# A decoder layer on eight cores: plain float32 matmuls with 128-column stationary weight blocks in place of split float32r products

## The chip, the cores and the metric

The program runs on the 8 NeuronCores of one Trainium2 chip, the same program on every core, without communication between them. The metric is the device time in microseconds of one execution, taken by the slowest core.

## The reference, cut to what matters

One decoder layer over 512 tokens of 1024 channels, all float32, then a final RMSNorm. `c` is one row of 1024 numbers.

```python
mod = silu(c) @ w_mod + b_mod                       # (1024) @ (1024 x 6144): six rows of 1024
shift_m, scale_m, gate_m, shift_f, scale_f, gate_f = split(mod, 6)
h = modulate(rms_norm(x, g_mix), shift_m, scale_m)
q, k, v, u, vs, gate_a, gate_s = split(h @ w_in)    # 512 columns each for q..vs, 1024 each for the gates
y_attn = attention(q, k, v) @ w_attn_br             # 8 heads of 64, causal here, over 512 tokens
y_sgu = (gelu(u) * (W_s @ rms_norm(gelu(vs), g_sgu) + b_s)) @ w_sgu_br    # W_s: 128 x 128 causal, per group
x = x + gate_m * ((sigmoid(gate_a) * y_attn + sigmoid(gate_s) * y_sgu) @ w_out)
h = modulate(rms_norm(x, g_ffn), shift_f, scale_f)
act, lin = split(causal_conv3(h @ w_up) , 2)        # 1024 x 5632, a depthwise convolution of width 3
x = x + gate_f * ((silu(act) * lin) @ w_down)       # 2816 x 1024
out = rms_norm(x, g_final)
```

The input factors that scale some vectors don't change the work.

## The kernel before

**Who computes what.** Each core owns 64 of the 512 tokens. It computes keys and values of all 512 tokens itself, and everything else for its own 64 tokens and two before them (the convolution's halo): `ROWS` = 66. The host rolls the tokens, so that all cores run one program. So each core reads every weight of the layer once: 118 tiles of 128 x 1024 float32 (512 KB each, `tiles`) and 48 such blocks of the transposed `w_mod` (`w_modT`).

**The order of the tiles.** T_KV: 8 tiles, each with one 128-row chunk of the weights of k and v. Then, in tiles that hold two chunks of 512 columns, T_Q (4), T_VS (4), T_U (4), T_GATES (16), T_BRANCH (8), T_OUT (8), T_UP (44, eleven groups of 4), T_DOWN (22). Every engine works through this order.

**How a product is made.** A float32 weight is split in two float32r parts, a rounded one (hi) and the rest (lo). For each tile ScalarE copies `raw` to `w_hi` (`round_to`, L413) and VectorE or GpSimd forms `w_lo` = `raw` - `w_hi` (`subtract_hi`, L324; GpSimd for the tiles in `POOL_TILES`, VectorE for the rest; VectorE also does the rounding of the tiles in `HI_BY_DVE`, L617). The activations are split in the same way (`h_hi`, `h_lo`; `part_hi`, `part_lo`; `g_hi`, `g_lo`). `product` (L900 to L902) then runs three matmuls: hi x hi, lo x hi, hi x lo. Outside the k projection the activations are the stationary operand (128 channels x 66 tokens) and 512 weight columns stream (256 in a part of T_DOWN), so the output has tokens on partitions. q, u, the merged branches and each group of the up projection are then turned back to channels on partitions by transposes (`turn`, L931). The norm of the second half is applied through a matmul with a scaled identity: `own` as the stationary operand (66 rows x 128 columns), `row_scale` as the moving one (66 columns), plain float32, 8 matmuls at L1101. Other plain float32 matmuls are the row of ones against `c` (L938), the sums of squares (L942), the scores (L994), the weighing of the values (L1009) and the gate rows (L1060).

**The six rows of `mod`.** VectorE multiplies and sums each `w_modT` block with silu(c) in one instruction (`sum_mod`, L626), 48 in all, 16 before and within the k/v stage and the rest spread over the tiles as `MODS_AFTER` says.

**Slots and queues.** `raw` has 9 slots, `w_hi` and `w_lo` 6, `mod_w` 6; from `WIDER` on there are 4 more of each of the first three, in space that attention has left. SP issues every DMA in program order: a tile waits until the lo part of the tile that held its slot is formed (`wait_lo` in `load_tile`, L341), a `w_modT` block until the sum has used its slot (L346). The order of work on ScalarE, VectorE and GpSimd is written out by hand: `round_to` and `split_to` with tile numbers stand between the other steps.

Of the kernel before, what the change touches and what calls it, by code (L numbers as in the profile page):

```python
# [25 lines left out]

T_KV = 0
T_Q = T_KV + KC
T_VS = T_Q + KC // 2
T_U = T_VS + KC // 2  # L40
T_GATES = T_U + KC // 2
T_BRANCH = T_GATES + 4 * KC // 2
T_OUT = T_BRANCH + 4 * WC // 2
T_UP = T_OUT + 2 * KC // 2
UP_GROUPS = 2 * D_FF // N
T_DOWN = T_UP + UP_GROUPS * KC // 2
TILES = T_DOWN + 2 * FC // 2
TILE = 2 * N
RAW_SLOTS, PART_SLOTS = 9, 6

MORE_SLOTS = 4
WIDER = T_OUT + 4
MOD_SLOTS = 6

DOWN_COLS = (slice(0, N), slice(N, N + N // 2), slice(N + N // 2, 2 * N))
UNIT = N // 2
DOWN_BANKS = (5, 7, 1)

T_DOWN_ENDS = (T_DOWN + FC // 2, T_DOWN + FC // 2 + -(-FC // 4), TILES)
HALVES = (slice(0, N), slice(N, 2 * N))  # L60

OWN_SQUARES, OWN_MEANS = (2, 5), (1, 3)
# [3 lines left out]
MODS_AFTER = {t: 1 for t in [*range(T_KV + 3, T_Q), T_Q, T_Q + 2, *range(T_VS, T_U), *range(T_U, T_U + 3),  # L66
                              *range(T_GATES + 1, T_BRANCH, 4), *range(T_BRANCH, T_UP - 4, 2), *range(T_UP + 1, T_UP + 2 * KC, 2)]}
LATE_MODS = iter([start + k for start in (GATE_M, SCALE_F, SHIFT_F, GATE_F) for k in range(KC)])

MODS = []  # L70
for t in range(TILES):
    MODS += [SCALE_M + t, SHIFT_M + t] if t < KC else []
    MODS += [next(LATE_MODS) for _ in range(MODS_AFTER.get(t, 0))]
assert len(MODS) == 6 * KC

POOL_TILES = {*range(T_Q), *range(T_Q + 1, TILES - 8, 2)}
HI_BY_DVE = {*range(T_UP + 3, T_DOWN + 8, 4)}


BY_DVE = 3  # L80

SGU_BANKS, ATTN_BANKS = (0, 1), (4, 6)

# [6 lines left out]
N_COLS = C_BCONV + 2 * FC  # L90

F32 = mybir.dt.float32
F32R = mybir.dt.float32r
# [4 lines left out]
def decoder_slice(nc, xT, cols_in, c_in, w_modT, tiles, w_near, w_far, keep_near, keep_far, keep_rows, b_tok, g_sgu, g_final,  # L98
                  mask_in, out):
    with ExitStack() as ctx:  # L100
# [3 lines left out]
        def held(scope):  # L104
            return lambda name, shape, dt=F32: scope.enter_context(nc.sbuf_tensor(name, shape, dt))

        sb = held(ctx)
        raw = sb("raw", [P, RAW_SLOTS, TILE])
        w_hi = sb("w_hi", [P, PART_SLOTS, TILE], F32R)
        w_lo = sb("w_lo", [P, PART_SLOTS, TILE], F32R)  # L110
# [1106 lines left out]
```

## Time and profile before

| | us |
|---|---|
| time, median of 3 runs | 363.34 (361.41 to 363.38) |
| profiled execution, slowest core (4), span from first to last instruction | 357.6 |
| the runs' median less that span (the profiled execution's own time isn't listed apart from the runs) | 5.7 |
| spans of the eight cores | 353.3 to 357.6 |

The profile records one execution. An engine's busy time says how long it had an instruction under way. A matmul shows as two rows, its weight load (PEld) and its stream (PE); a plain float32 matmul shows as two such pairs. The granted clock is 1.00 at the higher of TensorE's two levels (2.4 GHz) and 0.50 at the lower (1.2 GHz); the column starts with the first recorded change, at 30.2 us, and reads 1.00 before that whatever was granted. A mean duration of a matmul holds its latency, so a rate is read from the distance between starts, or from a merged piece of many.

### The profile page before, as it was taken

The page shows a single profiled execution, that of the slowest core. Times are in us where ns is not written, and L with a number is a line of the kernel's source. Part 1 is how long each engine was busy: PE and PEld are TensorE (multiplying, and loading weights), DVE is VectorE, ACT ScalarE, POOL GpSimd, SP SyncE. Part 2 cuts the span into 40 slices and gives each one's busy share as a digit, 9 for nine tenths or more (in the row PEclk, how much of TensorE's full clock was granted, in tenths as well). Part 3 has the DMA queues.
Part 4 walks back from the last instruction along what each step waited for, and adds up shares of the span by engine and source line. Part 5 has one row for each costly group of instructions (what it writes and reads, how often), then busy time and mean ns, then how long its engine had stood idle before and what let it go on. Part 6 is the DMA issues. An engine that isn't in the chain of part 4 may idle for free.

```text
span 357.6 us, 3694 instructions; the slowest of 8 cores (353.3 to 357.6 us)
## 1 busy us (share of the span) xinstructions
PE 273.9 (77%) x1216; PEld 170.7 (48%) x1216; DVE 312.5 (87%) x433; ACT 175.9 (49%) x276; POOL 188.1 (53%) x72
## 2 busy tenths in 40 slices
PE   4628796979985749999598739665799797777993
PEld 1206574657553325655364307332456454444692
DVE  2689888888992899979859976999999999999992
ACT  2641111115353774567256515555366675554762
POOL 0045664322287772628247910676656666655590
PEclk9999989989998978899899986999889899899898
DMA  7998567889999969997899996774667878888101
GB/s 184 313 325 261 164 179 218 251 247 319 341 338 352 302 186 319 302 345 239 312 329 326 317 350 208 250 251 140 235 235 253 279 252 282 293 280 252 54 0 31
DMA packets 25921, 90.38 MB, mean 253 GB/s; under 512 B 3176, under 2 KB 3304, under 8 KB 25901
## 3 DMA queue, kind: packets, MB, share of 16 engines
q1 hardware_dynamic: 25901, 90.13, 77.5%
q8 instruction: 10, 0.16, 0.2%
q14 instruction: 10, 0.08, 0.1%
HBM read 89.86 MB, written 0.26 MB: 252 GB/s over the span
## 4 chain that ended last, share of the span: by engine, by line
DVE 43%; PE 23%; issue 22%; POOL 9%; ACT 2%; POOLq 0%; ACTq 0%
DVE w_lo L324 12%; DVE w_lo_more L324 8%; PE bank L900 6%; POOL w_lo L324 6%; DVE mod_w L626 6%; PE bank L901 6%; PE bank L902 6%; DVE conv L841 5%; POOL x L396 3%; DVE g_lo L856 2%; DVE w_hi L617 1%; PE bank L994 1%; PE bank L1101 1%; PE bank L1009 1%; ACT h L447 1%
## 5 line engine op out<-in xcount | busy, mean ns | idle before, releaser
L324 POOL TENSOR_TENSOR w_lo<-raw,w_hi 128x1024 fp32r<-128x1024 f32 x41 | 120.1, 2937 | 128.8 <-ACT w_hi L413 102.9
L626 DVE CUSTOM_DVE_ANT_0 mod_w<-mod_w,c_act 128x1024 f32<-128x1024 f32 x48 | 85.1, 1792 | 1.8 <-DMA mod_w<-w_modT 1.8
L413 ACT CAST w_hi<-raw 128x1024 fp32r<-128x1024 f32 x72 | 72.8, 1045 | 11.4 <-DMA raw<-tiles 5.7
L324 DVE TENSOR_TENSOR w_lo<-raw,w_hi 128x1024 fp32r<-128x1024 f32 x35 | 60.7, 1736 | 0.4 <-ACT w_hi L413 0.4
L900 PE MATMUL bank<-w_hi,h_hi 128*128 128x512 f32 (+1 forms) x96 | 40.9, 426 | 12.5 <-POOL w_lo L324 6.7
L901 PE MATMUL bank<-w_hi,h_lo 128*128 128x512 f32 (+1 forms) x96 | 40.1, 418 | 0.0
L902 PE MATMUL bank<-w_lo,h_hi 128*128 128x512 f32 (+1 forms) x96 | 40.0, 416 | 0.0
L900 PE MATMUL bank<-w_hi,part_hi 128*66 128x512 f32 x64 | 28.0, 437 | 12.9 <-DVE w_lo L324 6.1
L447 ACT ACTIVATE h<-x,mod,gain 128x512 f32<-128x512 f32 x8 | 6.5, 814 | 49.4 <-issue 39.4
L900 PE MATMUL bank<-h_hi,w_hi 128*128 128x512 f32 x32 | 16.3, 508 | 18.3 <-DVE h_lo L676 18.3
L324 POOL TENSOR_TENSOR w_lo_more<-raw,w_hi_more 128x1024 fp32r<-128x1024 f32 x8 | 21.1, 2637 | 15.3 <-DVE w_hi_more L617 15.3
L900 PEld LDWEIGHTS bank<-w_hi,h_hi 128*128 128x128 f32 (+1 forms) x96 | 16.1, 167 | 24.4 <-issue 10.2
L901 PE MATMUL bank<-w_hi,part_lo 128*66 128x512 f32 x64 | 27.1, 423 | 0.0
L902 PE MATMUL bank<-w_lo,part_hi 128*66 128x512 f32 x64 | 26.7, 417 | 0.0
L900 PE MATMUL bank<-w_hi_more,part_hi 128*66 128x512 f32 x40 | 17.5, 437 | 9.8 <-DVE w_lo_more L324 6.4
L324 DVE TENSOR_TENSOR w_lo_more<-raw,w_hi_more 128x1024 fp32r<-128x1024 f32 x10 | 20.8, 2082 | 0.0
L900 PEld LDWEIGHTS bank<-w_hi,part_hi 128*66 128x66 f32 x64 | 9.4, 148 | 23.1 <-issue 10.2
L902 PEld LDWEIGHTS bank<-w_lo,h_hi 128*128 128x128 f32 (+1 forms) x96 | 16.1, 168 | 8.0 <-issue 1.6
L901 PEld LDWEIGHTS bank<-w_hi,h_lo 128*128 128x128 f32 (+1 forms) x96 | 16.1, 168 | 6.4 <-issue 1.4
L900 PEld LDWEIGHTS bank<-h_hi,w_hi 128*128 128x128 f32 x32 | 7.5, 234 | 24.4 <-DVE h_lo L676 14.4
L841 DVE SCALAR_TENSOR_TENSOR conv<-bank,cols,conv 128x64 f32<-128x64 f32 x88 | 18.8, 273 | 0.4
L324 POOL TENSOR_TENSOR w_lo<-raw_more,w_hi 128x1024 fp32r<-128x1024 f32 x5 | 12.0, 2404 | 12.2 <-DVE w_hi L617 12.2
(174 smaller groups left out, 596.6 us busy)
## 6 DMA issues: line engine op xcount, KB each, us to landing
raw<-tiles SPq DMA_DIRECT2D x94, 512.0 KB, 6.7
mod_w<-w_modT SPq DMA_DIRECT2D x48, 512.0 KB, 10.5
raw_more<-tiles SPq DMA_DIRECT2D x24, 512.0 KB, 6.6
x<-xT SPq DMA_DIRECT2D x4, 512.0 KB, 6.7
spatial<-w_near SPq DMA_DIRECT2D x1, 264.0 KB
out<-own SPq DMA_DIRECT2D x1, 256.0 KB, 3.0
spatial<-w_far SPq DMA_DIRECT2D x1, 132.0 KB
mask<-causal_mask SPq DMA_DIRECT2D x1, 132.0 KB
```

The lines of the kernel that those rows point to most:

```text
L324: return engine.tensor_tensor(lo_tile(t), raw_tile(t), hi_tile(t).bitcast(F32), ALU.subtract)
L396: pool.tensor_tensor(x[:, k], x[:, k], rstd[:], ALU.mult).then_inc(normed_by_pool, 1)
L413: act.copy(hi_tile(n), raw_tile(n)).then_inc(hi_by_act, 1)
L447: act.activation(h[:, k % 2], x[:, k], ACT.Identity, scale=gain[:, 0, k:k + 1], bias=mod[:, SHIFT_M + k:SHIFT_M + k + 1]).then_inc(h_summe ...
L617: dve.tensor_copy(hi_tile(n), raw_tile(n)).then_inc(hi_by_dve, 1)
L626: dve.tensor_tensor_reduce(w, w, c_act[:], 1.0, 0.0, ALU.mult, ALU.add, mod_sum[:, MODS[i]:MODS[i] + 1]) \
L841: ins = dve.scalar_tensor_tensor(out=conv[:, g % 3, j], in0=turned(2 + g % 2)[:, j, tap:tap + OWN], scalar=cols[:, at:at + 1], in1=conv[:, ...
L856: dve.tensor_tensor(g_lo[:, 2 * g:2 * g + 2, HALO:], glu[:, g % 2], g_hi[:, 2 * g:2 * g + 2, HALO:].bitcast(F32), ALU.subtract).then_inc(g ...
L900: pe.matmul(to, left_hi, right_hi, start=first, stop=False)
L901: pe.matmul(to, left_lo, right_hi, start=False, stop=False)
L902: return pe.matmul(to, left_hi, right_lo, start=False, stop=last)
L994: pe.matmul(bank[e][:ROWS], qT[rows, p], kT[rows, p], start=True, stop=True).then_inc(scores_done, 1)
```

## The change

- The split is gone: no `w_hi`, `w_lo`, `h_hi`, `h_lo`, `part_*`, `g_*`, no `round_to`, `split_to`, `subtract_hi`, `product`. Every product is one plain float32 `pe.matmul` on the weights as they landed.
- Outside k/v and vs the weights are the stationary operand, in blocks of 128 x 128, and the 66 tokens (64 in the down projection) stream. `dense` (L562 after the change) runs the 8 blocks of a tile, the host's `by_outputs` lays a tile out as 8 such blocks. All outputs have channels on partitions, so the transposes of q, u, merged and up go, the gates, norms and biases become per-partition columns, and the output is stored as (128, 8, 64).
- The sums of squares of the second and last norm are matmuls with ones (`sum_squares`, L705 after the change).
- One `ring` of 32 slots of 512 KB takes tiles and `w_modT` blocks in the order of `STREAM`: for each of the 8 k/v tiles two blocks and the tile, then 20 blocks, then 12 tiles each followed by a block, then the remaining tiles. A load waits until the item 32 places earlier is used.
- VectorE sums the blocks in four runs (16 within the k/v stage, then 24, 4, 4), all before `find_vs_mean`.
- GpSimd keeps the constants, one copy of the own tokens and 8 small multiplies at the end.

```diff
-RAW_SLOTS, PART_SLOTS = 9, 6
-MORE_SLOTS = 4
-MOD_SLOTS = 6
+SLOTS = 32
+EARLY_MODS, MIXED_TILES = 20, 12
+STREAM = []
+for k in range(KC):
+    STREAM += [("mod", 2 * k), ("mod", 2 * k + 1), ("tile", T_KV + k)]
+STREAM += [("mod", 2 * KC + n) for n in range(EARLY_MODS)]
+for n in range(MIXED_TILES):
+    STREAM += [("tile", T_Q + n), ("mod", 2 * KC + EARLY_MODS + n)]
+STREAM += [("tile", t) for t in range(T_Q + MIXED_TILES, TILES)]
...
+            def load(place):
+                kind, n = STREAM[place]
+                if place >= SLOTS:
+                    of, m = STREAM[place - SLOTS]
+                    sp.wait_ge(mod_used if of == "mod" else tile_done, m + 1)
+                source = w_modT[MODS[n]] if kind == "mod" else tiles[n]
+                sp.dma_start(ring[:, place % SLOTS], source).then_inc(landed[place % SLOTS], 16)
...
-            def product(to, left, right, first, last):
-                (left_hi, left_lo), (right_hi, right_lo) = left, right
-                pe.matmul(to, left_hi, right_hi, start=first, stop=False)
-                pe.matmul(to, left_lo, right_hi, start=False, stop=False)
-                return pe.matmul(to, left_hi, right_lo, start=False, stop=last)
+            def dense(to, t, first, blocks, moving):
+                for b in range(blocks):
+                    at = slice((first + b) * P, (first + b + 1) * P)
+                    ins = pe.matmul(to, tile_at(t)[:, at], moving(b), start=b == 0, stop=b == blocks - 1)
+                return ins
...
             for g in range(UP_GROUPS):
-                if g >= 2:
-                    pe.wait_ge(up_ready, g - 1)
-                project(bank[g % 2][:ROWS], of(part_hi, part_lo) if g else h2_part, T_UP + 4 * g, KC,
-                        lambda j: turn_up(g - 1) if g and j == 1 else None)
+                if g >= 4:
+                    pe.wait_ge(conv_done, g - 3)
+                for j in range(4):
+                    t = T_UP + 4 * g + j
+                    wait_landed(pe, ("tile", t))
+                    dense(turned(UP_BANKS[g % 4])[:, j], t, 0, BLOCKS, h2_part if t == T_UP else of(h2)).then_inc(tile_done, 1)
```

TensorE's order in the up projection before, from the turning of one group to the middle of the next (`part` is the normed activations, `w_hi_more` and `w_lo_more` slots of weight parts; the last figure is what streams):

```order
L931 MATMUL bank<-ident,up 128x66 x4
L900 MATMUL bank<-w_hi_more,part_hi 66x512
L901 MATMUL bank<-w_hi_more,part_lo 66x512
L902 MATMUL bank<-w_lo_more,part_hi 66x512
L900 MATMUL bank<-w_hi_more,part_hi 66x512
L901 MATMUL bank<-w_hi_more,part_lo 66x512
L902 MATMUL bank<-w_lo_more,part_hi 66x512
```

The same engine after the change, from the last gate tile through branch, out, the sums of squares and up (there `h` with `ring` is `h2`) to the first part of down:

```order
L562 MATMUL bank<-h,ring 128x66 x8
L562 MATMUL bank<-u,ring 128x66 x8
L573 MATMUL bank<-ident,probs 128x66 x8
L562 MATMUL bank<-u,ring 128x66 x8
L635 MATMUL bank<-probsT,v 64x66 x8
L562 MATMUL bank<-u,ring 128x66 x16
L562 MATMUL bank<-attn,ring 128x66 x32
L562 MATMUL bank<-merged,ring 128x66 x64
L705 MATMUL bank<-own_squares,ones 128x66 x8
L562 MATMUL bank<-h,ring 128x66 x352
L736 MATMUL bank<-glu,ring 128x64 x44
```

Six matmuls of 512 streamed columns per tile became eight of 66; within the up projection no other matmul stands between them any more.

VectorE's order in one up group before (two lo parts and a rounding by VectorE beside the convolution's taps at L841):

```order
L841 SCALAR_TENSOR_TENSOR conv<-bank,cols,conv 128x64 x8
L626 ISA mod_w,mod_sum<-mod_w,c_act 128x1024
L626 ISA mod_sum 128x1
L324 TENSOR_TENSOR w_lo_more<-raw,w_hi_more 128x1024
L852 TENSOR_TENSOR glu<-conv 128x128
L324 TENSOR_TENSOR w_lo_more<-raw,w_hi_more 128x1024
L617 CAST w_hi_more<-raw 128x1024
```

And after the change, from the norm's reciprocal on:

```order
L497 RECIPROCAL own_rstd<-own_rstd 128x66
L501 TENSOR_TENSOR h<-own,own_rstd 128x264 x2
L505 TENSOR_SCALAR h<-h,gain,mod 128x66 x4
L509 TENSOR_SCALAR h<-h,cols 128x4x2
L512 TENSOR_SCALAR h<-h,cols 128x4x2
L521 SCALAR_TENSOR_TENSOR conv<-bank,cols,conv 128x64 x16
L530 TENSOR_TENSOR glu<-conv 128x128
L521 SCALAR_TENSOR_TENSOR conv<-bank,cols,conv 128x64 x8
```

Only the taps and the product with `silu` are left there.

## Rows read from the trace of the kernel before

**Rows 1.** The page: the span, and each engine's busy time, share and instructions.

```profile
span 357.6 us, 3694 instructions; the slowest of 8 cores (353.3 to 357.6 us)
PE 273.9 (77%) x1216; PEld 170.7 (48%) x1216; DVE 312.5 (87%) x433; ACT 175.9 (49%) x276; POOL 188.1 (53%) x72
```

**Rows 2.** Busy time in stretches: window, length, then busy us per engine, clock, DMA.

```profile
84.80:108.70 23.90, 20.55 (x88) 13.77 (x88) 23.90 (x29) 12.47 (x16) 14.25 (x4) 1.00 1.00 339
...
260.00:280.00 20.00, 19.46 (x97) 11.93 (x95) 19.89 (x38) 13.96 (x28) 13.44 (x6) 0.94 0.78 266
```

**Rows 3.** SP's waits: line, what it waited for, total us, times, longest.

```profile
SPq L341 <- DVE w_lo L324: 85.9, 32, 11.6
SPq L346 <- DVE mod_sum L626: 69.5, 24, 10.7
SPq L341 <- POOL w_lo L324: 53.9, 21, 7.6
...
SPq L100 <- DMA out<-own: 2.4, 1, 2.4
```

**Rows 4.** The costliest groups: busy us, mean ns, idle before, releaser.

```profile
L324 POOL TENSOR_TENSOR w_lo<-raw,w_hi 128x1024 fp32r<-128x1024 f32 x41 | 120.1, 2937 | 128.8 <-ACT w_hi L413 102.9
L626 DVE CUSTOM_DVE_ANT_0 mod_w<-mod_w,c_act 128x1024 f32<-128x1024 f32 x48 | 85.1, 1792 | 1.8 <-DMA mod_w<-w_modT 1.8
L413 ACT CAST w_hi<-raw 128x1024 fp32r<-128x1024 f32 x72 | 72.8, 1045 | 11.4 <-DMA raw<-tiles 5.7
L324 DVE TENSOR_TENSOR w_lo<-raw,w_hi 128x1024 fp32r<-128x1024 f32 x35 | 60.7, 1736 | 0.4 <-ACT w_hi L413 0.4
...
L841 DVE SCALAR_TENSOR_TENSOR conv<-bank,cols,conv 128x64 f32<-128x64 f32 x88 | 18.8, 273 | 0.4
```

**Rows 5.** The DMA queue of the loads: packets, MB, share of 16 engines.

```profile
q1 hardware_dynamic: 25901, 90.13, 77.5%
```

**Rows 6.** Timeline near the start: start us, duration us, engine, line.

```profile
19.01 3.35 DVE L668 RECIPROCAL rstd<-rstd 128x512 f32<-128x512 f32 x1
...
24.77 0.81 ACT L447 ACTIVATE h<-x,mod,gain 128x512 f32<-128x512 f32 x1 [3.00 <-DVE x L673]
...
28.12 0.63 PE L902 MATMUL bank<-h_lo,w_hi 128*128 128x512 f32 x1
...
28.55 0.63 PE L900 MATMUL bank<-h_hi,w_hi 128*128 128x512 f32 x1
```

**Rows 7.** Timeline: plain float32 matmuls of other shapes, at the higher clock.

```profile
158.41 0.97 PE L1009 MATMUL bank<-probsT,v 128*64 128x66 f32 x16
...
160.85 1.08 PE L994 MATMUL bank<-kT,qT 64*66 64x512 f32 x4
...
163.31 0.66 PE L931 MATMUL bank<-ident,probs 66*128 66x66 f32 x8
...
272.21 1.91 PE L1060 MATMUL bank<-ident,mod 128*66 128x128 f32 x16
```

**Rows 8.** Line 1101: durations min/median/max, first and last start.

```profile
L1101 PEld LDWEIGHTS bank<-row_scale,own x16: 285/333/333, 214.8 to 218.0; 66*128 66x128 f32 x16
L1101 PE MATMUL bank<-row_scale,own x16: 421/421/477, 214.9 to 218.1; 66*128 66x66 f32 x16
```

**Rows 9.** Busy time around line 1101; the clock is third from the end.

```profile
211.10:214.80 3.70, 0.00 (x0) 0.00 (x0) 1.86 (x5) 1.63 (x5) 0.00 (x0) 0.50 0.98 358
214.80:218.10 3.30, 3.25 (x15) 3.25 (x16) 1.17 (x5) 0.00 (x0) 0.00 (x0) 0.50 1.02 326
218.10:221.30 3.20, 3.20 (x10) 1.85 (x10) 2.44 (x9) 2.65 (x6) 0.00 (x0) 0.50 0.49 200
221.40:231.00 9.60, 7.19 (x32) 3.84 (x31) 9.60 (x8) 5.56 (x7) 6.59 (x2) 1.00 0.59 183
```

**Rows 10.** Timeline of the end.

```profile
351.49 0.42 DVE L784 TENSOR_TENSOR merged<-bank,gate_row 66x256 f32<-66x256 f32 x1 [1.75 <-PE bank L902]
...
354.24 0.60 SPq L380 DMA_DIRECT2D out<-own  x1
```

More of the change, by code:

```diff
@@ L68 @@
[L68 to L82, printed above, removed]
+T_GATES = T_U + WC
+T_BRANCH = T_GATES + 2 * KC
+T_OUT = T_BRANCH + 2 * KC // 2
@@ L383, in _ @@
+            for n in range(2):
+                part = slice(n * WC, (n + 1) * WC)
+                sp.wait_ge(out_ready, n + 1)
+                sp.dma_start(out[:, part], final[:, part]).then_inc(out_landed, 16)
+            sp.wait_ge(out_landed, 32)
         @block.gpsimd
@@ new lines, in _ @@
+            then(dve.reciprocal(own_rstd[:], own_rstd[:]))
+            dve.wait_ge(mixed_in, KC)
+            for n in (1, 0):
+                half = slice(n * WC, (n + 1) * WC)
+                dve.tensor_tensor(h2[:, half], own[:, half], own_rstd[:].broadcast_to([P, WC, ROWS]), ALU.mult) \
+                    .then_inc(own_scaled, 2 - n)
+            dve.wait_ge(own_scaled, 3)
+            for k in range(WC):
+                ins = dve.tensor_scalar(h2[:, k], h2[:, k], gain[:, 1, k:k + 1], mod[:, SHIFT_F + k:SHIFT_F + k + 1],
+                                        ALU.mult, ALU.add)
@@ L1065, in _, with branch @@
-            spread_gate((2, 3), GATE_M, 1)
+            def branch(t, to, source):
+                wait_landed(pe, ("tile", t))
+                dense(to[:, t % 2 * 2], t, 0, WC, of(source))
+                dense(to[:, t % 2 * 2 + 1], t, WC, WC, of(source)).then_inc(tile_done, 1)
+            pe.wait_ge(scores_masked, 2 * WC)
+            pe.wait_ge(gated, 1)
+            for j in range(KC // 2):
+                branch(T_BRANCH + j, turned(j // 2), u)
+                if j == 0:
+                    turn_probs(WC - 1)
+                if j == 1:
+                    weigh_values(WC - 1)
@@ L1126, in _ @@
[L1126 to L1143 removed]
+            for j in range(KC // 2):
+                branch(T_BRANCH + KC // 2 + j, turned((4, 6)[j // 2]), attn)
@@ new lines, in merged_part, with sum_squares @@
+            def merged_part(k):
+                pe.wait_ge(merged_ready, k // WC + 1)
+                return merged[:, k]
+            for c in range(KC):
+                if c >= 3:
+                    pe.wait_ge(mixed_in, c - 2)
+                wait_landed(pe, ("tile", T_OUT + c))
+                dense(out_bank(c), T_OUT + c, 0, BLOCKS, of(merged) if c else merged_part).then_inc(tile_done, 1)
+            def sum_squares(to, n, c, rows):
+                pe.wait_ge(own_squared, n * KC + c + 1)
+                return pe.matmul(to[:, :rows], ones[:], own_squares[:, c, :rows], start=c == 0, stop=c == KC - 1)
@@ L1195 @@
             "xT": x[order].T,
-            "columns": np.concatenate(per_channel, axis=1),
+            "columns": np.concatenate([*per_channel, np.full((P, 1), core > 0, np.float32)], axis=1),
             **shared,
```

918 lines of the change are left out of this document (286 added, 632 removed).

## The prediction

> **What bounds the kernel now.** I read the busy times first. VectorE is busy for 312.5 of 357.6 us [rows 1], and the costliest groups are splits of weights on three engines (120.1 us in one group of GpSimd, 72.8 of ScalarE, 60.7 of VectorE, with smaller groups of the same kind behind them) and the sums of `w_mod` (85.1 us) [rows 4]. Then I read stretches. In the up projection (260 to 280 us) VectorE works for 19.89 of 20 us, while TensorE's 19.46 are latencies laid over each other and the DMA moves 266 GB/s [rows 2]. SP's waits say the same from the other side: 85.9 and 53.9 us of waiting for lo parts, 69.5 us for the sums of `w_mod` [rows 3]. So from about 220 us on the kernel runs at the pace of the splits on VectorE and GpSimd. Where loads aren't held back they bring 339 GB/s [rows 2]; at that rate the 90.13 MB [rows 5] take 266 us. This is the floor that is left when the splits go, if TensorE keeps up with a tile (512 KB) every 1.55 us.
>
> **What a dense product costs TensorE afterwards.** This decides. A plain float32 matmul is two pairs of weight load and stream. The nearest rows are line 1101: 128 stationary columns and 66 streaming, as in every `dense`, with 66 rows in place of 128. Its 16 streams start from 214.9 to 218.1 us, so one every 3.2 / 15 = 0.213 us, and the loads keep the same distance [rows 8], at the lower clock of 0.50 [rows 9]. What sets 0.213 is the load, not the stream: line 1009, with the same 66 streaming columns but 64 stationary ones, has 16 records in 0.97 us at the higher clock, which is (0.97 - 0.22) / 15 = 0.050 us each, a latency of 0.22 taken off [rows 7]; twice that is 0.10, half of 0.213. At the higher clock I take line 1060, whose records are as long in another way (128 streaming columns): (1.91 - 0.27) / 15 = 0.109 us [rows 7]. A tile has 8 blocks, 16 pairs: 16 x 0.213 = 3.41 us at the lower clock, 16 x 0.109 = 1.75 us at the higher. The first is more than twice the DMA's 1.55 us, the second just above it.
>
> The Trainium skill, TensorE: Matmul & The Clock Gate, section "LDWEIGHTS (loading the stationary operand)", has the load time as the column count divided by 1.2, in ns. For 128 columns that is 107 ns as an estimate, whatever the clock. The row at line 1101 shows 213 ns from load to load at the lower clock, so the measurement stands against the page. By the page's figure the stream would be the limit at the lower clock; this is rival D below.
>
> **Which clock.** At line 1101 TensorE was busy for 3.25 of 3.30 us and the clock stayed at 0.50; it was 1.00 only from 221.4 us, after ten matmuls that were mostly of 512 streamed columns had run for 3.2 us [rows 9]. It had fallen in the idle stretch before (TensorE 0.00 of 3.70 us, from 211.1) [rows 9]. The changed kernel has the same idle stretch: after the last out tile come the gated add, square, sum, root (each two hops), reciprocal, scaling, gain and halo, about 5 us. Then follow 352 matmuls of exactly the form of line 1101 and 176 of the down projection with 64 streaming columns, and no 512-column matmul at all among them. So I expect the lower clock from the start of the up projection to the end.
>
> **The parts, against the profiled execution of 357.6 us.** The sum gives a span; 5.7 us are added, the distance of the runs' median 363.34 from it.
>
> 1. *To the first gate tile: 121 us.* The k/v stage starts as before with rstd (19.01 + 3.35 = 22.4), one VectorE product, one 0.81 us activation [rows 6]: 24 us. It has 64 matmuls, 128 records of 512 columns. One float32r record of 512 columns takes 28.55 - 28.12 = 0.43 us at the lower clock [rows 6]; a plain record makes two such passes, so at the higher clock also 0.43: 55 us, and 3 for a low start; ends at 82. (Before, three float32r products.) The stream of loads meanwhile: up to the last `w_mod` block there are 68 ring places, 35.7 MB, with x, the columns and the small inputs 38.6 MB, at 339 GB/s 114 us, ends near 118. TensorE has 12 tiles between: vs 32 records x 0.43 = 13.8, q and u eight tiles of 1.75 to 3.41. That comes to 110 to 123 us. VectorE sums the 48 blocks at the rate at which they land (a sum takes at most its 1.79 us with GpSimd's splits beside it [rows 4], less without), then finds the norm of vs and the first scores, hidden under the first gate tiles. The bound from below is the loads' 118, from above 124.
>
> 2. *Gates, branch, out and the attention between: 101 us.* 32 tiles take 56 us at the higher clock, 109 at the lower. Scores, turns, value sums and token mixing take 10 us at the higher (1.08, 0.66 and 0.97 us a piece [rows 7], and 32 records of mixing) and 20 at the lower. The first tiles arrive at the loads' pace after thin work, so the clock is low there. Later, scores of 512 columns and value sums stand between the tiles; whether these bring the clock back no row shows, and the time is the slowest core's. Both ends: 66 + 4 of waits = 70 us, or 133. I take half the tiles at each clock: 82 + 15 + 4 = 101. The second norm adds 5 (bounded by 4 and 7, which is what stood idle before line 1101). Up starts at 227 us; ends 196 and 259.
>
> 3. *Up: 150 us.* 352 matmuls, 704 x 0.213. Nothing else binds: VectorE's 8 taps of 273 ns [rows 4] and ScalarE's shares are about 3 us of each group's 13.7. The ring is full, since a load waits only for a tile used 32 places back.
>
> 4. *Down: 78.5 us.* 352 + 16 records (sums of squares) x 0.213. The last group's convolution, some 4 us, lies under the first column's 20 matmuls (8.5 us). If TensorE were at the higher clock it would nearly still.
>
> 5. *End: 6 us.* The add, square, sum, root, reciprocal, product and store replace a chain that took 354.24 - 351.49 = 2.75 us to the store [rows 10] and 2.4 us of waiting for it [rows 3].
>
> 227 + 150.2 + 78.5 + 6 = 461.7, and 5.7: **467 us**. The splits go from all three engines, and so do the float32r products, transposes, gate rows and line 1101; none of it is in the sum, since TensorE's dense products take the place of the splits as the bound. The bounds with the clock low from the up projection on are 436 (all before it high) and 499 (all low from the gates on).
>
> **Rivals.**
>
> A is the forecast, 0.63.
>
> C: the clock stays low from the first gate tile on some core: 259 + 234.7 + 5.7 = 499. For it: once low, dense tiles alone don't raise it; against: the scores have the 512 columns that did at 218 us. 0.22.
>
> W, faster: TensorE keeps or regains the higher clock in the up projection. Up is then 704 x 0.109 = 77, down 40: 196 + 77 + 40 + 6 + 5.7 = 325 us. For it: the engine is never idle there, and rows of full streaming show the clock at 1.00 [rows 2]. Against it: line 1101. It decides where 60 of the 66 tiles run high, since each gives back 1.66 us of the 104 between 467 and 363. 0.08.
> The Trainium skill, TensorE: Matmul & The Clock Gate, section "Why this matters for your kernels", says that keeping TensorE continuously busy brings it to its full clock. By that rule the up projection would come out as W; the row at line 1101, busy throughout and still at 0.50, speaks against it, though it is one short stretch with only 66 rows.
>
> D, faster: the load of a full 128-row block doesn't hold the stream back, and a pair takes 0.11 us even at the lower clock (the stream alone, twice line 1009's 0.05). A tile is then 1.76 us, and the time 325 us again. Against it: in rows 8 the loads themselves stand 0.213 us apart. 0.04.
>
> E: the higher clock in part of the up or down projection, near 400 us. 0.03.
>
> **Range and chances.** A and C together hold 0.85 and reach from 436 to 499; I take 4 us more on either side for the loads' rate and the end: 432 to 503. A alone, without its edges: 440 to 490. Faster by over 1% are W and D, 0.12; slower by over 1% are A, C and E, 0.87 (E at 400 is slower too, its edge gives 0.01 within 1%). One per cent is about what a measurement of this kernel can tell from no change.
>
> **What would show it.** In the changed profile: the group L562 with `h2`, 704 records, 0.213 us apart over some 150 us, clock 0.50 throughout; PEld nearly always busy; VectorE below half; SP waiting for tile_done; the DMA slices low from the middle on; k/v from 24 to 82 us at clock 1.00; the first gate tile near 121. Wrong would be: clock 1.00 in up (W), starts 0.11 us apart at clock 0.50 (D), or a start of up outside 196 to 259.

## The result

| | us |
|---|---|
| before, median of 4 runs | 362.38 (360.67 to 363.38) |
| after, median of 4 runs | 493.19 (492.36 to 499.32) |
| ratio after / before | 1.3623, 95% interval 1.3538 to 1.3707 |
| profiled execution of after: own time, span (core 2) | 492.62, 490.9 |
| spans of its eight cores | 485.2 to 490.9 |

The change makes the kernel slower by 36%. The fourth run of after (499.32 us), like single runs of some kernels below, fell in a slower state in which cores of one die show a lower granted clock and a longer span; ratios are taken without such runs. The forecast was 467 with a range of 432 to 503. TensorE became the bound and ran at the lower clock through up and down, as forecast; the clock was lost earlier than forecast, at 146 us, and the size was 26 us short. One measured number replaces the 5.7 us that the prediction added outside the span: the profiled execution's own time is 1.7 us above its span.

The page of the profile after, with span, busy times, clock slices, loads and costliest groups (they answer to [rows 1], [rows 5] and [rows 4]):

```profile
span 490.9 us, 4863 instructions; the slowest of 8 cores (485.2 to 490.9 us)
PE 458.3 (93%) x2040; PEld 398.0 (81%) x2040; DVE 127.6 (26%) x330; ACT 60.0 (12%) x141; POOL 5.3 (1%) x16
...
PEclk9999999559995555555555555555555555555555
...
q1 hardware_dynamic: 26095, 90.26, 56.4%
...
L562 PE MATMUL bank<-h,ring 128*128 128x66 f32 x1088 | 218.9, 400 | 12.8 <-DMA ring<-tiles 9.6
L736 PE MATMUL bank<-glu,ring 128*128 128x64 f32 x352 | 76.5, 421 | 0.0
...
L367 DVE CUSTOM_DVE_ANT_0 ring<-ring,c_act 128x1024 f32<-128x1024 f32 x48 | 58.5, 1224 | 36.7 <-DMA ring<-w_modT 36.3
```

VectorE fell from 87% to 26%, ScalarE from 49% to 12%, GpSimd from 53% to 1%: the splits are gone, as the change says. The bytes are nearly the same (90.26 MB against 90.13). TensorE and its weight load took over as the bound. The row `PEclk` tells the rest: two slices are at 5 tenths where q and the start of vs stand, and from the thirteenth slice on the granted clock is 5 tenths to the end.

SP's waits, which were for split tiles and for sums of `w_mod` in [rows 3], are now for TensorE:

```profile
SPq L222 <- PE bank L562: 183.7, 63, 9.9
```

Busy time in stretches of core 2 (window, length, busy us of PE, PEld, DVE, ACT, POOL, then clock, DMA share, GB/s); these answer to [rows 2] and [rows 9]:

```profile
20.00:82.00 62.00, 56.87 (x128) 24.88 (x128) 47.10 (x92) 8.85 (x12) 0.00 (x0) 1.00 1.00 328
82.00:122.00 40.00, 32.08 (x96) 18.07 (x96) 19.57 (x32) 1.67 (x2) 0.00 (x0) 0.70 1.00 329
122.00:143.00 21.00, 21.00 (x178) 18.80 (x176) 8.94 (x26) 7.50 (x16) 0.00 (x0) 1.00 1.00 329
143.00:148.00 5.00, 5.00 (x36) 3.62 (x34) 1.23 (x5) 0.61 (x2) 0.00 (x0) 0.83 1.00 321
148.00:160.00 12.00, 12.00 (x59) 10.03 (x59) 1.29 (x5) 0.00 (x0) 0.00 (x0) 0.50 1.00 324
...
256.00:410.00 154.00, 152.56 (x715) 152.59 (x716) 21.18 (x100) 19.03 (x59) 0.00 (x0) 0.50 0.36 116
410.00:486.00 76.00, 75.94 (x356) 75.75 (x356) 3.71 (x15) 3.72 (x11) 3.18 (x8) 0.50 0.00 1
```

Three things are to be seen here. Up (256 to 410 us) has TensorE and its loads busy nearly all the time at clock 0.50, while the DMA moves 116 GB/s. The gates begin at 1.00. And the clock falls between 143 and 148 us, in the token mixing, though TensorE is busy for 5.00 of 5.00 us there; it doesn't come back.

TensorE's timeline around that point and at the two stages before it (start us, duration us, line; the count is of records):

```profile
89.92 13.89 PE L562 MATMUL bank<-h,ring 128*128 128x66 f32 x64 [9.60 <-DMA ring<-tiles]
103.61 2.02 PE L611 MATMUL bank<-ring,h 128*128 128x512 f32 x2
105.55 1.97 PE L612 MATMUL bank<-ring,h 128*64 128x512 f32 x2
...
109.16 1.07 PE L612 MATMUL bank<-ring,h 128*64 128x512 f32 x2
...
118.39 1.12 PE L611 MATMUL bank<-ring,h 128*128 128x512 f32 x2
...
120.45 1.12 PE L611 MATMUL bank<-ring,h 128*128 128x512 f32 x2
...
123.52 14.51 PE L562 MATMUL bank<-h,ring 128*128 128x66 f32 x128
...
147.88 3.68 PE L562 MATMUL bank<-h,ring 128*128 128x66 f32 x16
```

The piece at 123.52 us is u and the first four gate tiles: (14.51 - 0.28) / 127 = 0.112 us a record at clock 1.00. The piece at 147.88 us is one gate tile: (3.68 - 0.42) / 15 = 0.217 at 0.50. So the same instruction costs about twice as much behind the mixing as ahead of it.

### The profile page after: what moved, and what is told of

Its sections match the earlier page's. It is cut to its first block, busy times and chain, and to the rows that moved or that the text cites. A ratio compares the mean times of both kernels' runs of the same rounds, so it can differ in the third digit from the quotient of the medians.

```text
span 490.9 us, 4863 instructions; the slowest of 8 cores (485.2 to 490.9 us)
## 1 busy us (share of the span) xinstructions
PE 458.3 (93%) x2040; PEld 398.0 (81%) x2040; DVE 127.6 (26%) x330; ACT 60.0 (12%) x141; POOL 5.3 (1%) x16
## 3 DMA queue, kind: packets, MB, share of 16 engines
q1 hardware_dynamic: 26095, 90.26, 56.4%
## 4 chain that ended last, share of the span: by engine, by line
PE 80%; DMA 11%; SPq 7%; DVE 1%; issue 0%; ACT 0%; DVEq 0%
PE bank L562 56%; PE bank L736 15%; DMA ring<-w_modT 8%; SPq L222 6%; DMA ring<-tiles 3%; PE bank L611 2%; PE bank L612 2%; PE bank L705 1%; PE bank L635 1%; PE bank L620 1%; PE bank L573 1%; PE bank L646 0%; PE bank L647 0%; SPq L214 0%; DVE h L505 0%
## 5 line engine op out<-in xcount | busy, mean ns | idle before, releaser
L562 PEld LDWEIGHTS bank<-h,ring 128*128 128x128 f32 x1088 | 216.9, 312 | 19.1 <-issue 18.6
L562 PE MATMUL bank<-h,ring 128*128 128x66 f32 x1088 | 218.9, 400 | 12.8 <-DMA ring<-tiles 9.6
L736 PE MATMUL bank<-glu,ring 128*128 128x64 f32 x352 | 76.5, 421 | 0.0
L736 PEld LDWEIGHTS bank<-glu,ring 128*128 128x128 f32 x352 | 75.9, 333 | 0.0
L367 DVE CUSTOM_DVE_ANT_0 ring<-ring,c_act 128x1024 f32<-128x1024 f32 x48 | 58.5, 1224 | 36.7 <-DMA ring<-w_modT 36.3
L521 DVE SCALAR_TENSOR_TENSOR conv<-bank,cols,conv 128x64 f32<-128x64 f32 x88 | 18.9, 277 | 132.6 <-ACT conv L329 132.2
L593 PE MATMUL bank<-h,ring 128*128 128x512 f32 x64 | 30.5, 622 | 5.9 <-ACT h L273 5.9
L593 PEld LDWEIGHTS bank<-h,ring 128*128 128x128 f32 x64 | 12.7, 201 | 23.4 <-issue 23.4
L597 PE MATMUL bank<-ring,h 128*128 128x512 f32 x64 | 28.8, 592 | 0.0
L562 PE MATMUL bank<-merged,ring 128*128 128x66 f32 x128 | 27.5, 421 | 0.0
L562 PEld LDWEIGHTS bank<-merged,ring 128*128 128x128 f32 x128 | 27.4, 333 | 0.0
L562 PE MATMUL bank<-u,ring 128*128 128x66 f32 x64 | 14.3, 422 | 0.0
L562 PEld LDWEIGHTS bank<-u,ring 128*128 128x128 f32 x64 | 14.0, 332 | 0.1
L562 PE MATMUL bank<-attn,ring 128*128 128x66 f32 x64 | 13.9, 421 | 0.0
L562 PEld LDWEIGHTS bank<-attn,ring 128*128 128x128 f32 x64 | 13.8, 333 | 0.0
L611 PE MATMUL bank<-ring,h 128*128 128x512 f32 x16 | 10.5, 746 | 0.0
```

What stands on the lines that cost most here:

```text
L367: dve.tensor_tensor_reduce(w, w, c_act[:], 1.0, 0.0, ALU.mult, ALU.add, mod_sum[:, MODS[i]:MODS[i] + 1]) \
L521: ins = dve.scalar_tensor_tensor(out=conv[:, g % 3, j], in0=turned(UP_BANKS[g % 4])[:, j, tap:tap + OWN], scalar=cols[:, at:at + 1], in1=c ...
L562: ins = pe.matmul(to, tile_at(t)[:, at], moving(b), start=b == 0, stop=b == blocks - 1)
L593: ins = pe.matmul(bank[c][:], w[:, c * P:(c + 1) * P], h[:, k], start=k == 0, stop=k == KC - 1)
L597: ins = pe.matmul(bank[4 + n][:], h[:, k, n * P:(n + 1) * P], w[:, N:], start=k == 0, stop=k == KC - 1)
L611: pe.matmul(bank[4][:], h[:, k, :P], w, start=k == 0, stop=k == KC - 1)
```

## The experiments

All kernels are the changed one with the edit shown. The kernel before, run beside them on the same chips, took 362.8 to 362.9 us. What was to be found out: why up and down stay at 0.50 for 230 us without a pause, whether it is the load or the stream that sets 0.213 us, and where the clock is lost.

### A burst of wide matmuls ahead of up

`burst(to, 5)` is five plain float32 matmuls with 512 streamed columns each, ten records, whose result nothing reads. They are issued while the norm ahead of up is worked out.

```diff
+            burst(bank[4][:], 5)
             for g in range(UP_GROUPS):
```

> Edit: just before the up projection, while TensorE waits for h2, five plain float32 matmuls of 512 streamed columns go to a bank that nobody reads. Theory T (the time is TensorE's clock: dense work of 66 streamed columns keeps whichever level it finds, so once low it stays low, once high it stays high): the burst raises the clock to 1.00, starts in up go from 0.213 to 0.112 us, up from 150 to about 79 us, down from 79 to about 41, total 493 - 108 + 4 for the burst = about 388. Rival N (narrow work is itself granted the lower level and pulls the clock down again): 490 to 497, with a few microseconds at 1.00 after the burst. Rival I (only idleness lowers the clock, and something else holds it): no difference from T here, it is told apart by the other runs.

Measured: 393.82 us (393.61 to 394.04), 99 us less than after, for ten records that were added. TensorE's windows of core 4 (the burst begins at 261.53 us, up at 267.37):

```profile
262.00:265.00 3.00, 3.00 (x5) 1.20 (x4) 2.56 (x8) 1.54 (x5) 0.00 (x0) 0.58 0.00 1
265.00:345.00 80.00, 80.00 (x702) 78.57 (x701) 19.19 (x90) 16.07 (x50) 0.00 (x0) 1.00 0.72 224
```

The clock rises within the burst (0.50 until 264 us, 1.00 from 265) and then stays at 1.00 for up and down (down's 352 records took 40.4 us); the 702 records in 80 us are the end of the burst and nearly all of up. So up's narrow work doesn't lower the clock either: it keeps the one that it finds. The theory's 388 was 6 us low. The sums of squares ahead of up began at 258.12 us here and at 250.62 in the profiled run of after: the stages before were slower, at a granted clock of 0.81 (see the last section). The profiled runs below share this on the cores shown.

### 128 tokens streamed in up and down

```diff
-                return h2[:, k]
+                return h2_wide[:, k]
```

`h2_wide` has 128 columns, 62 of them a constant. The same was done for `glu` in down, with banks laid out for 128 columns and a ring of 29 slots.

> Edit: in up and down 128 columns stream in place of 66 and 64 (62 and 64 of them are constants whose products nobody reads), the weight loads are as before, the ring has 29 slots for space. Theory T (a record takes the longer of load and stream, and it is the thin stream that leaves the clock low): the added columns cost nothing, as the load takes 0.213 us anyway, and the clock rises soon after the start of up; up about 79 + 3, down about 41, total about 385. Rival L (load and stream both count, or the streams bound it): each record takes longer, 0.213 + 0.10 at the lower level, total over 600, or, if the clock rises, at least 20 us more than T gives. Rival N (the clock stays low under dense loads of 128 columns whatever streams): 493.

Measured: 393.68 us median of three (392.11, 393.68 and 413.31), ratio to before 1.0824 (1.0768 to 1.0879). The clock reached 1.00 some us into up and stayed. TensorE's timeline of up, as one piece:

```profile
263.00 81.56 PE L571 MATMUL bank<-h,ring 128*128 128x128 f32 x704 [3.20 <-DVE h L518]
```

81.56 us for 704 records holds the first ones at the lower clock; down took 40.8 us for 352 records of 128 streamed columns, against 40.4 for 64 in the run before. Twice the stream costs nothing at 1.00: a record has the length of its load. And it brings the clock up by itself. That refutes L and N. The theory's 385 was 7 to 9 us low; 5.6 of them are up's later start (263.0 us for 257.4).

### Roles swapped back in up

The tokens stationary (66 columns), 512 weight columns streaming, plain float32; up's outputs land transposed and are read so, which makes the output another one than the reference's.

```diff
-                    dense(turned(UP_BANKS[g % 4])[:, j], t, 0, BLOCKS, h2_part if t == T_UP else of(h2))
+                    for half in range(2):
...
+                        ins = pe.matmul(bank[UP_BANKS[g % 4]][:ROWS], h2[:, k], tile_at(t)[:, half * N:(half + 1) * N],
+                                        start=k == 0, stop=k == KC - 1)
```

> Edit: in up alone the roles of before with plain float32: the activations (66 columns) are loaded and 512 weight columns stream, two matmuls a tile. The outputs of up land transposed, where the convolution doesn't expect them, so the rest of the layer works on other numbers; nothing else is left out. By cycles a tile costs the same: 4 records of 1024 cycles against 16 of 256. Theory T: the clock rises within the first tiles; up takes 44 x 4 x 0.43 = 76 us and a few for the low start, and down then runs high too, as narrow work keeps what it finds, about 41: total 493 - 150 + 79 - 79 + 41 = about 384. Rival N: up 79 us, but down falls back to the lower level and takes 79: total about 422. Rival F (plain float32 itself is what is slow, not the roles): up stays at 150 or more, total 490 or more.

Measured: 389.25 us (389.05 to 389.45), ratio 1.0723 (1.0692 to 1.0754). Up on core 4:

```profile
263.77 77.86 PE L725 MATMUL bank<-ring,h 128*66 128x512 f32 x176 [3.20 <-DVE h L509]
```

Up is 77.9 us in 176 records, the same as 704 narrow ones at clock 1.00, and down, narrow as before, took 40.4 us behind it, so it ran at 1.00 too. N and F are refuted; the theory's 384 was 5 us low, for the later start. So the choice of the stationary operand decides nothing by its own cost; it decides through the clock.

### Half of the token mixing left out

```diff
-                    pe.matmul(to, vs[:, 0, at], spatial[:, 0, g], start=True, stop=False)
-                    ins = pe.matmul(to, vs[:LATER, 1, at], spatial[:LATER, 1, g], start=False, stop=True)
+                    ins = pe.matmul(to, vs[:, 0, at], spatial[:, 0, g], start=True, stop=True)
```

> Edit: the token mixing leaves out its second half (8 matmuls with 64 rows, the products of the later window), so the mixed tokens are incomplete; the clock of the changed kernel fell at about 146 us, within the mixing, with TensorE never idle. Theory T (the clock fell because the mixing matmuls, 64 columns loaded and 64 rows in half of them, start only every 0.13 us): without the second half the clock stays at 1.00 through gates, branch and out, until the idle stretch before up: gates from 147 on take about half, up starts near 212 in place of 257, total about 446. Rival M (it fell for another reason, such as the dense narrow work before it): fall at the same place, total 490 to 493.

Measured: 452.18 us (451.78 to 452.57), ratio 1.2457 (1.2421 to 1.2493). Windows of core 6:

```profile
150.00:193.00 43.00, 43.00 (x363) 40.14 (x359) 8.40 (x31) 7.54 (x20) 0.00 (x0) 0.81 1.00 331
193.00:215.00 22.00, 21.04 (x184) 20.76 (x182) 4.49 (x13) 2.38 (x9) 0.00 (x0) 0.98 1.00 334
215.00:225.00 10.00, 7.67 (x36) 7.70 (x37) 2.31 (x9) 1.44 (x4) 0.00 (x0) 0.60 0.89 304
225.00:375.00 150.00, 150.00 (x705) 150.00 (x705) 21.16 (x99) 19.39 (x58) 0.00 (x0) 0.50 0.35 117
```

TensorE's timeline of the shorter mixing:

```profile
149.77 0.78 PE L646 MATMUL bank<-spatial,vs 128*64 128x66 f32 x16
```

With the shorter mixing the clock isn't lost there (0.81, see the last section), and gates, branches and out hold it or more. It is lost instead in the 10 us that hold the norm's idle 3.2 us, and up is again 705 records in 150 us. M is refuted; the theory's 446 was 6 us low, since up began at 217.3 us for the 212 taken.

The edit did more than halve the work. In after 32 records of mixing took 4.70 us (143.18 to 147.88), 0.13 us or more from start to start; here the 16 with 128 rows took 0.71 us (the next matmul starts at 150.48), 0.044 us each. So the wide spacing goes with the second matmul of each pair, which has 64 rows and adds to the same output. Which of the two, the change of rows or the pairwise sum, spaces the records isn't shown; nor is whether the clock was lost by the spacing or by the length of the stretch, as the edit changes both.

### 64 of the 128 stationary columns in up

```diff
-                    dense(turned(UP_BANKS[g % 4])[:, j], t, 0, BLOCKS, ...)
+                        ins = pe.matmul(turned(UP_BANKS[g % 4])[:P // 2, j], tile_at(t)[:, b * P:b * P + P // 2], h2[:, b],
...
```

> In the up projection each matmul loads only 64 of its 128 stationary columns and streams the same 66 tokens; the other half of the outputs of up is left out. Theory T (the load of the stationary block sets the time of a record, and the clock follows how much of the time TensorE spends streaming): about 0.11 us a record while the clock is low, then the share of streaming doubles, the clock comes back to 1.00 within up and stays through down, 0.06 us a record, so up takes 42 to 50 us instead of 150 and the whole 345 to 355 us. Rival F (a fixed cost of some 0.2 us for each record, whatever is loaded): the record stays at 0.21 us and the time at 493. Rival S (the load sets the time but the clock stays low whatever is streamed beside it): 0.11 us a record to the end of up, 75 us, down 79 us at 0.50, 418 us in all.

Measured: 355.43 us (one run). Windows of core 1 at the start of up, and up as one piece:

```profile
265.00:267.00 2.00, 2.00 (x21) 2.00 (x20) 0.00 (x0) 0.00 (x0) 0.00 (x0) 0.50 0.16 35
...
269.00:272.00 3.00, 3.00 (x50) 3.00 (x49) 0.33 (x2) 1.29 (x4) 0.00 (x0) 0.92 0.67 182
272.00:310.00 38.00, 38.00 (x633) 37.93 (x630) 19.50 (x92) 16.30 (x51) 0.00 (x0) 1.00 0.99 322
```

```profile
263.62 44.16 PE L724 MATMUL bank<-h,ring 128*64 128x66 f32 x704 [3.21 <-DVE h L509]
```

At 0.50 there are 21 records in 2 us, 0.095 us each, a little under half of 0.213: half the load, about half the time, with the stream unchanged. That refutes the fixed cost (F), and the rise to 1.00 within some 6 us of the start of up refutes S. The load sets the record. The total is 0.4 us above the theory's range. Half of the outputs of up are left out, so this is no way to run the kernel.

### The burst in the middle of up

```diff
+                if g == 6:
+                    burst(bank[4][:], 5)
```

> The same five dense 512-token matmuls as in the run with the burst ahead of up, but put after 6 of up's 11 groups. Theory T (128-column work keeps whichever clock it finds): 0.213 us a record for the 6 groups ahead of it (82 us), then 1.00 and 0.112 us for the 5 behind it (36 us) and for down (40 us): 425 to 432 us. Rival P (the clock low in up is a matter of power or of what ran before, and the burst ahead of up only helped because TensorE had idled): the burst in mid-stream changes nothing or only for some us, 490 to 495 us.

Measured: 437.83 us (one run). TensorE's timeline of core 1:

```profile
265.65 82.16 PE L562 MATMUL bank<-h,ring 128*128 128x66 f32 x384 [3.20 <-DVE h L509]
347.60 7.01 PE L713 MATMUL bank<-kT,ones 128*128 128x512 f32 x10
354.44 35.84 PE L562 MATMUL bank<-h,ring 128*128 128x66 f32 x320
```

82.16 / 384 = 0.214 us a record ahead of the burst and 35.84 / 320 = 0.112 behind it, in one execution, with the same operands and no pause between them. P is refuted: in the middle of a stage that never paused, ten wide records were enough to change the level. The total was 6 us above the theory's range, all of it before up, which began at 265.65 us and not at 257.4.

### vs with full loads

```diff
-                    ins = pe.matmul(bank[5][:LATER], h[:, k, P:WINDOW], w, start=k == 0, stop=k == KC - 1)
+                    ins = pe.matmul(bank[5][:], h[:, k, P:2 * P], w, start=k == 0, stop=k == KC - 1)
```

> In the projection of vs the second matmul of each pair loads 128 columns of h instead of 64 (the extra 64 outputs are not read). Theory A (records of 128 and of 64 stationary columns in turn cost more than 128 in every one, since a change of the columns in use breaks the overlap of load and stream): the 32 records take 13.8 us as in k and v, 0.43 us each, instead of 18.9; the whole 486 to 490 us. Rival B (vs is slow for another reason, as that h is read with a stride or that the clock or a bank's readers hold it): 0.50 to 0.59 us a record still, 492 to 494 us.

Measured: 498.03 us (one run), above both theories' totals. From 33 us on the execution had a granted clock of about 0.81 in k and v and in the gates, where after had 1.00 (up began at 262.85 us for 257.4), so the total decides nothing. One window of core 6 for it:

```profile
130.00:140.00 10.00, 10.00 (x78) 10.00 (x77) 3.54 (x11) 4.68 (x8) 0.00 (x0) 0.81 0.99 293
```

The records decide, when they are set beside a run at the same clock (the run with the late burst; first fence full loads, with two pieces of k and v ahead of them, second 128 and 64 in turn):

```profile
83.72 4.38 PE L593 MATMUL bank<-h,ring 128*128 128x512 f32 x8
87.92 4.38 PE L597 MATMUL bank<-ring,h 128*128 128x512 f32 x8
...
116.32 1.23 PE L611 MATMUL bank<-ring,h 128*128 128x512 f32 x2
117.37 1.23 PE L612 MATMUL bank<-ring,h 128*128 128x512 f32 x2
118.42 1.23 PE L611 MATMUL bank<-ring,h 128*128 128x512 f32 x2
```

```profile
119.04 1.34 PE L611 MATMUL bank<-ring,h 128*128 128x512 f32 x2
120.30 1.27 PE L612 MATMUL bank<-ring,h 128*64 128x512 f32 x2
121.51 1.34 PE L611 MATMUL bank<-ring,h 128*128 128x512 f32 x2
```

From one L611 to the next it is 2.10 us for four records with full loads and 2.47 with alternating ones: 0.525 against 0.618 us. Loading 64 columns fewer makes a record 0.09 us longer. In k and v of the same execution it is 4.20 us for eight records, also 0.525. B's 0.50 to 0.59 was meant at clock 1.00; at 0.81 vs with full loads costs what k and v cost, so nothing else slows it. Theory A holds for the record; why the change of width costs that is not shown.

### 128 tokens streamed in q, u and the gates, and the burst

q, u and the gates stream 128 tokens (the layout of `h` has them anyway), and the burst stands ahead of up. No result uses the extra columns.

```diff
-                return h[:, k, FIRST:WINDOW]
+                return h[:, k, FIRST:FIRST + P]
...
-                dense(turned(2)[:, c], T_Q + c, 0, BLOCKS, own_h).then_inc(tile_done, 1)
+                dense(wide(2)[:, c], T_Q + c, 0, BLOCKS, own_h).then_inc(tile_done, 1)
...
+            burst(bank[4][:], 5)
             for g in range(UP_GROUPS):
```

> The output is the reference's. q, u and the gates stream 128 tokens with each block instead of 66 (62 of them unused), and five dense 512-token matmuls stand ahead of up, nothing else. Theory T: the gates come back to 1.00 after the token mixing and hold it through the branches and the out projection, 4 to 7 us are won at q, up starts at 200 to 215 us instead of 257, up and down run at 1.00: 332 to 348 us, under the 363 of the kernel before. The loads, 90.26 MB at 329 GB/s from 16 us on, end at 291 us and don't bound it. Rival W (wide streams cost time at the high clock, for the load of 128 columns and the stream of 128 no longer hide one another): 52 us more in q, u and gates. Rival M (the mixing drops the clock and the gates don't bring it back): 393 us as with the burst alone.

Measured: 348.5 us (five of six runs between 347.82 and 348.99, one at 377.40), ratio to before 0.9602 (0.9580 to 0.9625): faster than both before and after, and 0.5 us above the theory's range. Windows of core 6, and u with the first gates:

```profile
150.00:160.00 10.00, 10.00 (x64) 8.77 (x63) 1.30 (x5) 0.00 (x0) 0.00 (x0) 0.60 1.01 340
160.00:180.00 20.00, 20.00 (x153) 17.65 (x152) 5.74 (x22) 4.72 (x14) 0.00 (x0) 0.81 1.01 329
...
220.00:300.00 80.00, 80.00 (x708) 79.04 (x707) 19.63 (x92) 16.75 (x52) 0.00 (x0) 1.00 0.76 239
```

```profile
123.67 17.35 PE L565 MATMUL bank<-h,ring 128*128 128x128 f32 x128
```

The clock still dips in the mixing on this core (0.60; on cores 0 and 5 it stays at 0.81), but with the wide gate tiles it comes back, and up starts at 221.6 us instead of 257.4. M is refuted. So is W: the 128 records of u and the first gates take 17.35 us with 128 tokens and took 17.29 with 66 at the same clock in the two runs before this one. Up started later than the forecast 200 to 215 because k, v and most of what follows up to the gates ran at 0.81, not 1.00 (14.51 us for those records in the profiled run of after), and because nothing like the 4 to 7 us was won at q: vs began at 102.69 us behind a wait of 1.31 us for VectorE's copies of v, which stand behind the sums of `w_mod`, and at 103.61 in after.

### The same without the burst, and with full loads in vs

```diff
-            burst(bank[4][:], 5)
             for g in range(UP_GROUPS):
```

> The output is the reference's. As the run with the wide streams and the burst, but without the burst ahead of up. Theory T (the 3.2 us in which TensorE waits for h2, behind the narrow sums of squares, drop the clock, and up's narrow work then keeps the lower level): up starts 4.3 us earlier, at 217 us, and takes 150 us at 0.50, down 79 us: 450 to 458 us. Rival B (the wide streams alone are enough, the burst only cost its 4.3 us): 342 to 346 us.

Measured: 456.62 us (456.48 to 456.68), ratio 1.2587 (1.2547 to 1.2627). Up started at 221.49 us behind 3.20 us of idle time, and its 368 records before 300 us took 78.74 us:

```profile
216.34 1.95 PE L708 MATMUL bank<-own_squares,ones 128*128 128x66 f32 x16
221.49 78.74 PE L565 MATMUL bank<-h,ring 128*128 128x66 f32 x368 [3.20 <-DVE h L512]
```

```profile
218.00:219.00 1.00, 0.29 (x3) 0.15 (x2) 0.32 (x1) 0.32 (x1) 0.00 (x0) 1.00 1.01 348
219.00:220.00 1.00, 0.00 (x0) 0.00 (x0) 0.97 (x3) 0.00 (x0) 0.00 (x0) 0.65 1.06 360
220.00:221.00 1.00, 0.00 (x0) 0.00 (x0) 0.96 (x5) 0.91 (x3) 0.00 (x0) 0.50 0.89 315
```

The clock is still 1.00 when the sums of squares end, and falls while TensorE stands idle. So 3.2 us of idle time cost 108 us behind them. The burst isn't needed for what it computes; ten records in the place of the idle time save the 108. B is refuted.

In the other kernel the burst stays, and the edit of vs is added:

```diff
+                    ins = pe.matmul(bank[5][:], h[:, k, P:2 * P], w, start=k == 0, stop=k == KC - 1)
```

> The output is the reference's. As the run with the wide streams and the burst, and the second matmul of each pair in vs loads 128 columns of h instead of 64. Theory A (alternating widths of load cost 0.09 us a record): the 32 records take 16.8 us at a granted clock of 0.81 (13.8 at 1.00) instead of 19.7, and all of it stays until the end: 344 to 347 us. Rival H (something behind vs, the loads of tiles, takes the gain back): 348 to 349 us as before it.

Measured: 345.48 us (344.18 to 345.69, and one run at 354.08), ratio 0.9514 (0.9483 to 0.9544), the fastest kernel here, 3.0 us under the one with the burst and alternating loads. The interval of that one (0.9580 to 0.9625) lies wholly above. On core 7, the first records of vs and what follows the last:

```profile
102.53 1.34 PE L614 MATMUL bank<-ring,h 128*128 128x512 f32 x2 [1.28 <-DVE v L414]
...
119.56 1.28 PE L623 MATMUL bank<-kT,qT 64*66 64x512 f32 x4
```

vs took 17.0 us (102.53 to 119.56) where it took 19.8 without the edit (102.69 to 122.46): 2.7 us saved, near the 32 x 0.09 = 2.9 of the records, and all of it stays until the end. H is refuted.

## Why the prediction was right, and where two of its steps missed

**The bound.** TensorE's stationary loads took the place of the splits, on every core, and VectorE fell to 26%. As forecast.

**0.213 us a record at the lower clock, 0.109 at the higher.** Up took 150.1 us (257.4 to 407.5) for the forecast 150.2; down with its last sums of squares 79.4 for 78.5. The small group at line 1101 [rows 8] carried 229 us of forecast to within 1 us, though it had 66 rows where the new matmuls have 128. At the higher clock the runs with bursts had 0.112. That the load sets it, which the prediction took from line 1009 [rows 7], was shown by the run with half loads. Rival D is refuted: pairs started 0.213 us apart at clock 0.50.

The Trainium skill, TensorE: Matmul & The Clock Gate, section "LDWEIGHTS (loading the stationary operand)", has columns divided by 1.2, which is 107 ns for 128 columns. The prediction held this against the 213 ns of line 1101, and that reading was too quick: a plain float32 record makes two passes over its streamed columns (0.43 us for 512 at the higher clock, what a float32r record takes at the lower [rows 6]). If it loads twice too, an estimate by the page's figure is 2 x 107 = 214 ns, and the trace agrees with it at the lower clock. At the higher clock a record took 112 ns here, half of that.

**The clock low through up and down.** Right, 0.50 for 230 us. Of the reason given, the second half is what held in after: 66-token work doesn't bring the clock back (the run with the late burst). The first half, that the norm's idle time drops it, had nothing to do in after, where the clock had been low since 146 us; that it would have dropped it is shown by the run with half the mixing and the wide run without the burst. Rival W was refuted for this kernel. The Trainium skill, TensorE: Matmul & The Clock Gate, section "Why this matters for your kernels", says that continuous work brings TensorE to its full clock. The trace of after doesn't agree: it has no pause of TensorE from 257.4 to 485 us and is at 0.50 throughout, and the measurement decides. What the prediction didn't say is the other half: the same work would have held 1.00 had it found it, so that 99 of the 131 us hang on the few microseconds ahead of up (the burst's run against after). (The prediction's count of tiles that W needs was a little low: 104 us at 1.66 each are 63 of the 66, not 60.)

**Step 1, first gate tile at 121 us: measured 130.7, 9.7 late and outside the bounds of 118 to 124.** k/v ran from 23.4 to about 80 us, as forecast. Then the step erred in three terms, which all came late. The loads moved 329 GB/s where 339 [rows 2] was taken, and less in the first 10 us (224 GB/s from 4 to 10 us), so the tile of q came at 89.9 us after 9.60 us of waiting. q then ran at the low clock that this wait had left, 13.9 us. And vs took 18.9 us instead of 13.8, in two parts: its first six records still found the low clock, 5.6 us (103.61 to 109.16) for the 2.6 of the forecast's 0.43 each, and the other 26 took 0.51 us each at the higher clock, 13.4 us for 11.2, which is the cost of alternating widths that the run with full loads showed. TensorE's 41 us behind the wait, not the last `w_mod` block, set the time.

**Step 2, 101 us and 5 of the norm: measured 126.7, 20.7 more, inside its bounds.** The prediction had half the tiles at each clock and the low half first. It was the other way round and worse: u and the first six gate tiles were at 1.00, the clock fell at 146 us in the mixing, and for the other 26 tiles neither the scores' 512 streamed columns nor anything else up to the end brought it back. This is the largest miss, and its result, 259, is what rival C had for the start of up. The sum of C was 499, so the measured 493.2 lies nearer to C than to the forecast. It is also above the 440 to 490 that the prediction gave its forecast alone; the wider range held it because C's end was taken in. The mixing stood in the forecast only as a few microseconds of matmuls. The run with half of it shows the place: without the fall at 146 us the time is 41 us less, some 4 us of it the shorter mixing itself.

**End and outside.** 4.0 us for 6, and 1.7 outside the span for 5.7: 6 us less than forecast, which hides a part of the 30 us that steps 1 and 2 were short. 130.7 + 126.7 + 150.1 + 79.4 + 4.0 + 1.7 = 492.6, the profiled execution's own time.

## What to carry to other kernels

When plain float32 weights become the stationary operand and few tokens stream, count the loads, one per pair, and find out what clock the stage will find, not only whether it is busy: whether a record takes 0.213 or 0.112 us was decided here by what stood ahead of the stage. Where a stage of narrow matmuls follows a dependent chain, as a norm, wide matmuls in the wait (even useless ones) were worth 99 and 108 us here, and streaming 128 columns in place of 66 cost nothing, as the load is as long. Before such a change, find in the trace of the kernel before where the long run of narrow work will begin, and read the granted clock of the stretch just ahead of it.

## What the runs showed of the hardware that was not expected

- A long stage of dense matmuls with 128 stationary and 64 or 66 streamed columns keeps whichever clock it finds: 0.50 for 230 us in after, 1.00 for 120 us behind ten records of a burst. With 64 stationary columns and the same 66 streamed it doesn't: there the clock rose from 0.50 within some 6 us.
- The clock fell in a stretch in which TensorE was busy for 5.00 of 5.00 us, 32 records of 64 stationary columns and 66 streamed. They started 0.13 us apart there, where records of nearly the same form, with 128 rows each, started 0.095 us apart in the run with half loads, raised the clock, and then started 0.058 us apart (x312 in 18.0 us). Half of the mixing's records have only 64 rows; without these the others started 0.044 us apart, and the clock held.
- One core of one run of after took 439.1 us at a mean clock of 0.706, while the seven others took 487.9 to 492.0 at 0.624 to 0.627. That is some 50 us less, near what the run with half the mixing gained, so whether the mixing loses the clock probably differs by core and execution; that core has no trace.
- The records have a third value of the granted clock, 0.81, from 33 us on in most runs of the experiments, where the profiled run of after had 1.00. The times follow it: u and the first gates 17.3 us in place of 14.5. It goes with up starting at 263 to 266 us in the runs with an unchanged first part (267.4 behind the burst). Cores of one execution can differ: with 128 tokens in up and down, cores 0 and 1 had 1.00 between 33 and 60 us and spans of 383.6 and 380.5 us, the other six 0.81 to 0.84 and 388.7 to 390.4. What brings it on was not tried.
- Stationary widths of 128 and 64 in turn cost 0.09 us a record more than 128 each time.
- The sums of `w_mod` take 1224 ns each in after, which has no splits on GpSimd, and had a mean of 1792 ns before [rows 4]. There the median was 1216 ns and the longest 3420: some sums were held up, most were not. That GpSimd's splits held them up is likely but wasn't tried.
